# Where a halved LayerNorm's weight chunk is split, and the order of its statistics and rows

### What does this kernel compute?

```python
def layer_norm(x, g, b):
    mu = jnp.mean(xf, -1, keepdims=True)
    var = jnp.mean(jnp.square(xf - mu), -1, keepdims=True)
    return ((xf - mu) * lax.rsqrt(var + LN_EPS) * g + b)

xp = layer_norm(DN_ALPHA * xp + mp, ln_mix_g[i], ln_mix_b[i])     # mp: the mixer's output
xp = layer_norm(DN_ALPHA * xp + jnp.square(jax.nn.relu(xp @ w1)) @ w2, ln_ffn_g[i], ln_ffn_b[i])
# the 8 sample tokens (xs) the same
```

### Which lines change?

The low part of the fourth chunk behind six halved norms goes from GpSimd to VectorE, which makes it behind its last row (`low_of(fourth)`); `by_dve` lists these chunks so that the waits count the right semaphore, and GpSimd skips them. `first_stats` handles one half, and the second half's come after the first half's last statistics, except in the S5 layer's gated norm, where the first half's last statistics come after two instead of five eighths of the second half of the last tile. The load of ScalarE's table for the logarithm goes ahead of the last rows' squares. VectorE makes the first half's last two low parts before the second half's first two rows, not behind them, and TensorE takes the second half's first rounded row ahead of the first half's last low part.

```diff
@@ -387,7 +387,9 @@
         tn += MIX_CHUNKS[kind] + MLP_TILES
     CHUNKS = cn
     L = len(kinds)
-    by_dve = [(y["c"] + (AHEAD + 1 if y["i"] else 0), y["c"] + AHEAD + 4 * HEADS) for y in plan if y["kind"] == 0]
+    by_dve = [(y["c"] + (AHEAD if y["i"] else 0), y["c"] + AHEAD + 4 * HEADS) for y in plan if y["kind"] == 0]
+    by_dve += [(y["c"] + AHEAD, y["c"] + AHEAD + 1) for y in plan if y["kind"] == 1]
+    by_dve += [(y["cm"] + AHEAD, y["cm"] + AHEAD + 1) for y in plan]
     y5 = plan[kinds.index(2)]
     by_dve.append((y5["c"] + AHEAD - 2 * KT, y5["c"] + AHEAD + 2 * KT))
 
@@ -595,7 +597,6 @@
                 if y["i"]:
                     pool.wait_ge(chunk_done, y["c"])
                     load_masks()
-                    low_at(y["c"] + AHEAD)
                 pool.wait_ge(lvl_ready, 9 * 8 * (y["j"] + 1))
                 split(mixA, splits(y["i"], 1))
                 tail = y["c"] + 32
@@ -660,7 +660,10 @@
 
             for half in range(2):
                 c0 = y["cm"] + 32 * half
-                with pool.Fori(0, HHALF // 4) as i:
+                if half == 0:
+                    for c in range(1, 4):
+                        low_at(c0 + c + AHEAD)
+                with pool.Fori(1 - half, HHALF // 4) as i:
                     for c in range(4):
                         low(i * 4 + (c0 + c + AHEAD), (c0 + c + AHEAD) % SPL, (c0 + c + AHEAD) % RAW)
                 c1 = c0 + HHALF
@@ -748,7 +751,8 @@
                         act.activation(side(xh[:, m, :], h), row, ACT.Identity, bias=shift).then_inc(xh_ready, 1)
                     act.activation(side(x[:, m, :], h), row, ACT.Identity, bias=shift).then_inc(x_ready, 1)
 
-            act.preload_act_table_set("natural_log_exp_and_others")
+            if other_half is not None:
+                act.preload_act_table_set("natural_log_exp_and_others")
             mean_square(0)
             deviation(0)
             if other_half is not None:
@@ -1292,6 +1296,8 @@
                     high_at(tail + m + AHEAD)
                     if m < KT - 1:
                         squares(ln, tile_out, ttail + m + 1, m)
+                        if m == KT - 2:
+                            act.preload_act_table_set("natural_log_exp_and_others")
                     else:
                         last_square(ln, 0, ttail + m)
             if y["kind"] == 1:
@@ -1350,6 +1356,8 @@
                                 act.wait_ge(rot_stored[a], 16 * ((KT - 1 - a) // 3 + 1))
                         if m < KT - 1 or not halved(ln + 1):
                             squares(ln + 1, tile_out, t1 + m + 1, m)
+                            if m == KT - 2 and halved(ln + 1):
+                                act.preload_act_table_set("natural_log_exp_and_others")
                         else:
                             last_square(ln + 1, 0, t1 + m)
                         if feeds_s5(ln + 1):
@@ -1426,7 +1434,7 @@
                 ins = dve.scalar_tensor_tensor(out, side(x[:, KT - 1, :], h), ALPHA, src, ALU.mult, ALU.add)
             ins.then_inc(half_out if h == 0 else tile_out, 1)
 
-        def norm_halves(ln, y, second):
+        def norm_halves(ln, y, second, fourth):
 
             p0 = passes[ln]
 
@@ -1441,6 +1449,8 @@
 
                 for m in ms:
                     row, gain = side(lw[:, NORM_ROWS[m % 4], :], h), lnp[:, 2 * (ln % 2), y["i"], m:m + 1]
+                    if h and m < 2:
+                        low_part(0, KT - 2 + m)
                     if m == 0:
                         dve.wait_ge(var_ready, p0 + h + 1)
                     if m >= 4:
@@ -1451,8 +1461,6 @@
                     dve.scalar_tensor_tensor(row, row, gain, side(rstd, h), ALU.mult, ALU.mult).then_inc(norm_ready, 1)
                     if m >= 2:
                         low_part(h, m - 2)
-                    elif h:
-                        low_part(0, KT - 2 + m)
 
             def low_part(h, m):
 
@@ -1472,6 +1480,8 @@
             rows(1, range(KT))
             low_part(1, KT - 2)
             low_part(1, KT - 1)
+            if fourth is not None:
+                low_of(fourth)
 
         def norm(ln, y):
 
@@ -1956,9 +1966,9 @@
                     residual(tail + m, ttail + m, m, "whole")
                 last_residual(tail + KT - 1, ttail + KT - 1, "whole", ln, 0)
             if y["kind"] == 2:
-                norm_halves(ln, y, lambda: last_gated(1))
+                norm_halves(ln, y, lambda: last_gated(1), y["cm"] + AHEAD)
             else:
-                norm_halves(ln, y, lambda: last_residual(tail + KT - 1, ttail + KT - 1, "whole", ln, 1))
+                norm_halves(ln, y, lambda: last_residual(tail + KT - 1, ttail + KT - 1, "whole", ln, 1), y["cm"] + AHEAD)
             for half in range(2):
                 t1 = y["tm"] + 24 * half
                 g1 = HHALF * (2 * y["i"] + half)
@@ -1987,7 +1997,8 @@
                     if half and feeds_s5(ln + 1):
                         low_of(end[0] + AHEAD)
             if halved(ln + 1):
-                norm_halves(ln + 1, y, lambda: last_residual(*end, "second", ln + 1, 1))
+                norm_halves(ln + 1, y, lambda: last_residual(*end, "second", ln + 1, 1),
+                            plan[y["i"] + 1]["c"] + AHEAD if y["i"] < L - 1 else None)
             else:
                 norm(ln + 1, y)
 
@@ -2090,11 +2101,12 @@
                     remaining(0, k - 1)
                 if k == 1:
                     last_stats(ln, 1, T - 1)
-            remaining(0, KT - 1)
             for k in range(KT - 2):
                 rounded(1, k)
                 if k:
                     remaining(1, k - 1)
+                else:
+                    remaining(0, KT - 1)
             remaining(1, KT - 3)
             for one in tiles:
                 rounded(1, KT - 2, [one])
@@ -2102,14 +2114,12 @@
                 remaining(1, KT - 2, [one])
                 remaining(1, KT - 1, [one])
 
-        def first_stats(ln):
+        def first_stats(ln, h):
 
             pe.wait_ge(sum_ready, ln + 1)
-            for h in range(2):
-                pe.matmul(mb[:, h, 0:NH2], ones_mean[:], side(rsum, h), start=True, stop=False)
+            pe.matmul(mb[:, h, 0:NH2], ones_mean[:], side(rsum, h), start=True, stop=False)
             pe.wait_ge(sq_added, 7 * (ln + 1))
-            for h in range(2):
-                pe.matmul(mb[:, 2 + h, 0:NH2], ones_mean[:], side(rsq, h), start=True, stop=False)
+            pe.matmul(mb[:, 2 + h, 0:NH2], ones_mean[:], side(rsq, h), start=True, stop=False)
 
         def last_stats(ln, h, T):
 
@@ -2126,8 +2136,9 @@
         def last_tile(ln, n, T, hi, lo, k0, start):
 
             chunk(low_count(n), n % SPL, T, hi, lo, k0, start, True, hs=(0,)).then_inc(half_done, 1)
-            first_stats(ln)
+            first_stats(ln, 0)
             last_stats(ln, 0, T)
+            first_stats(ln, 1)
             chunk(low_count(n), n % SPL, T, hi, lo, k0, start, True, hs=(1,)).then_inc(chunk_done, 1)
 
         def stats(ln, ready, n):
@@ -2558,10 +2569,11 @@
                 n, T = c0 + 2 * KT - 1, t0 + 2 * KT - 1
                 pe.wait_ge(tile_out, T - 1)
                 chunk(low_count(n), n % SPL, T, xh, xl, 0, True, True, hs=(0,)).then_inc(half_done, 1)
-                first_stats(ln)
-                chunk(low_count(n), n % SPL, T, xh, xl, 0, True, False, ks=range(5), hs=(1,))
+                first_stats(ln, 0)
+                first_stats(ln, 1)
+                chunk(low_count(n), n % SPL, T, xh, xl, 0, True, False, ks=range(2), hs=(1,))
                 last_stats(ln, 0, None)
-                chunk(low_count(n), n % SPL, T, xh, xl, 0, False, True, ks=range(5, KT), hs=(1,)).then_inc(chunk_done, 1)
+                chunk(low_count(n), n % SPL, T, xh, xl, 0, False, True, ks=range(2, KT), hs=(1,)).then_inc(chunk_done, 1)
             else:
                 pair(tail, ttail, splits(y["i"], 1), (KT - 1,) if y["kind"] == 0 else range(KT))
                 for m in range(2, KT - 1):
```

### What did one profiled run look like?

How to read it: one execution, slowest core, us unless ns; L and a number is a source line. 1 busy time by engine, 2 the same in 40 slices (tenths; PEclk the granted TensorE clock), 3 DMA queues, 4 the chain that set the end, 5 groups by cost and what they waited for, 6 DMA issues and landing times.

```text
span 2891.5 us, 55402 instructions
## 1 busy us (share of the span) xinstructions
PE 2765.4 (96%) x22280; PEld 2689.3 (93%) x22280; DVE 1568.3 (54%) x2553; ACT 1075.1 (37%) x1751; POOL 882.8 (31%) x457
## 2 busy tenths in 40 slices
PE   7999899999999999999996999999999998999997
PEld 7999899999978999999995898999989998999997
DVE  5555475062335643888698748416155555670542
ACT  4555442122431344422225435212255554521222
POOL 1000344445333225444310113444520001544442
PEclk9999899999989999999997999999999999999998
DMA  4333223332244442334257432333233332232322
GB/s 161 98 103 98 67 82 90 92 92 90 73 123 136 157 150 63 103 97 144 80 190 234 146 97 79 93 89 95 88 103 95 99 104 68 80 102 88 95 87 66
DMA packets 129477, 303.47 MB, mean 105 GB/s; under 512 B 11570, under 2 KB 61362, under 8 KB 129178
## 3 DMA queue, kind: packets, MB, share of 16 engines
q1 hardware_dynamic: 75552, 226.72, 26.1%
q10 hardware_dynamic: 48346, 54.71, 5.8%
q0 software_dynamic: 5408, 19.66, 1.9%
HBM read 266.88 MB, written 36.79 MB: 105 GB/s over the span
## 4 chain that ended last, share of the span: by engine, by line
PE 43%; DVE 6%; ACT 2%; issue 1%; DMA 1%; ACTq 0%; SPq 0%; DVEq 0%
PE lp L2012 12%; PE lp L2014 12%; PE lp L2013 12%; PE mb L2178 1%; DVE pqb L1494 1%; DVE pqb L1620 1%; DVE wl L1627 1%; PE mb L2497 1%; DVE xl L1463 1%; DVE lw L1448 1%; PE lp L2510 1%; PE lp L2527 0%; DVE lw L1451 0%; PE mb L2195 0%; PE lp L2037 0%
## 5 line engine op out<-in xcount | busy, mean ns | idle before, releaser
L2012 PE MATMUL lp<-xh,wh 128*128 128x260 f32 x3712 | 1075.1, 290 | 7.2 <-ACT lw L932 2.1
L2014 PE MATMUL lp<-xh,wl 128*128 128x260 f32 x3712 | 1052.1, 283 | 0.0
L2013 PE MATMUL lp<-xl,wh 128*128 128x260 f32 x3712 | 1049.2, 283 | 0.0
L548 POOL TENSOR_TENSOR wl<-raw,wh 128x1024 fp32r<-128x1024 f32 x291 | 720.9, 2478 | 937.3 <-ACT wh L691 525.5
L2012 PEld LDWEIGHTS lp<-xh,wh 128*128 128x128 f32 x3712 | 702.7, 189 | 26.3 <-issue 14.9
L2013 PEld LDWEIGHTS lp<-xl,wh 128*128 128x128 f32 x3712 | 702.3, 189 | 0.6
L2014 PEld LDWEIGHTS lp<-xh,wl 128*128 128x128 f32 x3712 | 701.7, 189 | 0.0
L2012 PE MATMUL lp<-hh,wh 128*128 128x260 f32 x2048 | 578.9, 283 | 0.0
L2014 PE MATMUL lp<-hh,wl 128*128 128x260 f32 x2048 | 578.6, 283 | 0.0
L2013 PE MATMUL lp<-hl,wh 128*128 128x260 f32 x2048 | 576.8, 282 | 0.0
L2012 PEld LDWEIGHTS lp<-hh,wh 128*128 128x128 f32 x2048 | 385.4, 188 | 0.1
(11 more groups left out here) (379 smaller groups left out, 3468.8 us busy)
## 6 DMA issues: line engine op xcount, KB each, us to landing
raw<-in_wstream SPq DMA_DIRECT2D x389, 512.0 KB, 3.6
s<-in_s_in ACTq DMA_DIRECT2D x16, 512.0 KB, 4.5
vb<-hg_v ACTq DMA_DIRECT2D x16, 512.0 KB, 4.8
out_hg_s<-s ACTq DMA_DIRECT2D x16, 512.0 KB, 3.3
pg<-in_kpages POOLq DMA_DIRECT2D x16, 512.0 KB, 5.9
pg<-in_vpages POOLq DMA_DIRECT2D x16, 512.0 KB, 5.0
s_q<-pqb ACTq DMA_DIRECT2D x8, 640.0 KB, 6.9
qn<-s_q SPq DMA_DIRECT2D x7, 640.0 KB, 5.7
```

Source lines behind the costliest of these rows:

```text
L548: pool.tensor_tensor(wl[:, s, :], raw[:, r_, :], wh[:, s, :].bitcast(F32), ALU.subtract).then_inc(w_low, 1)
L2012: pe.matmul(bank(T, h), wh[:, slot, w], hi[:, k0 + k, t], start=first, stop=False)
L2013: pe.matmul(bank(T, h), wh[:, slot, w], lo[:, k0 + k, t], start=False, stop=False)
L2014: ins = pe.matmul(bank(T, h), wl[:, slot, w], hi[:, k0 + k, t], start=False, stop=last)
```

### How long did it take before?

| | before |
|---|---|
| median of 3 runs | 2900.68 us (2893.25 to 2901.9) |
| profiled execution | 2893.38 us, span 2891.5 us |
| PE busy | 2765.4 us (96%) |
| DVE busy | 1568.3 us (54%) |
| ACT busy | 1075.1 us (37%) |
| POOL busy | 882.8 us (31%) |
| mean granted TensorE clock | 0.979 |

### What did the forecast say?

TensorE bounds the kernel, running dry at norms where rows arrive too slowly. Five norms of 2.17 + 0.4 = 13 us, gated norm 0.8, kernel end and attention norm 1 to 2: about 15 off 2900.7, so 2885 us, range 2876 to 2894.

### Did it help?

Faster: a run takes 0.61% less time than it did.

The changed kernel took 2875.84 us as a median of 8 runs (2871.89 to 2883.74), beside 2896.97 us for the kernel before (2888.66 to 2902.49, 8 runs). The ratio is 0.9939, with an interval of 0.9921 to 0.9957: about 17.7 us less, 12.5 to 22.9 by the interval. Faster was forecast, by about 15 us counted from 2900.7.

What follows compares the result with a forecast made beforehand.

Steps and rivals of the forecast that it cites:

- The main cause: Second half-norm of the last layer's mixer: GpSimd's fourth-chunk low part makes a VectorE subtraction take 2.59 us, usually 0.42.
- The size of the stall: VectorE's row chain at each affected norm, about five: 2.59 - 0.42 = 2.17 us back.
- The norm behind the attention layer's mixer: The attention layer's norm, put together with the end of the kernel: 1 to 2 us gained.
- The earlier statistics: Each affected norm: first half's statistics two matmuls earlier and table load ahead give 0.3 to 0.5 us more.
- The gated norm: Gated norm, where TensorE waits 1.9 us for its first row: some 0.8 us more gained.
- The order of the last low part: Second half-norm: new order removes the first 0.58 us wait; mostly the same chain as the stall, so not added.
- The fear of the 1.23 us: VectorE's 1.23 us delay fourth chunk and first hidden tiles, second half's first row 0.8 us later: 2913 us; slower 0.04.
- The total: Whole kernel: about 15 us off 2900.7, predicted 2885 us; faster 0.78, within 0.3% 0.18.
- the 0.4 us of the sum: Statistics and table load as counted in the sum, beside 2.17 us at each of five norms.

### Why was the prediction right?

**The main cause.** GpSimd's split of the next product's fourth weight chunk (the making of its low part) ran in the middle of VectorE's row operations at six norms, and each time a VectorE subtraction that takes 0.42 us took 2.59 to 2.63. VectorE's rows pace TensorE there, so TensorE stood still. In what follows, a norm's stage is the stretch from the 60th matmul ahead of the next product's first row to the first matmul of its fourth tile. With that split alone moved to VectorE behind the rows, the stage lost 2.14 to 2.17 us at each of the four norms where the granted clock is equal, and the kernel took 0.9957 of the time (0.9929 to 0.9984), some 12.4 us less. The whole change took 0.9939 (0.9921 to 0.9957), some 17.7 us less. With everything but that move the kernel took 0.9999 (0.9977 to 1.0020). With GpSimd making the split behind the rows the stall was gone too, at 0.9960 (0.9942 to 0.9979). So it was the overlap in time that cost, not the engine.

**The size of the stall.** It was forecast as 2.59 - 0.42 = 2.17 us a norm, and measured as that. But it was counted at five norms, from a sum of waits (14.7 us) divided by one norm's share (2.8 us). The trace before has the long subtraction at six, at 400.1, 776.9, 1166.6, 1761.4, 2138.3 and 2512.5 us; the list of these subtractions (ns: min/median/max) gives it away by its maximum:

```profile
L1463 DVE TENSOR_TENSOR xl<-x,xh x96: 420/423/2632, 386.1 to 2518.2; 128x260 fp32r<-128x260 f32 x96
```

Counting the long operations themselves would have given 13.0 us from this term, not 10.9. The norm behind the attention layer's mixer, put at 1 to 2 us together with the end of the kernel, has the stall like the others: its stage lost 2.33 us (32.26 to 29.93). From the hundredth-last matmul to its end the kernel lost 0.46 us more (30.78 to 30.32).

**The earlier statistics.** The first half's statistics two matmuls earlier, with ScalarE's table loaded ahead, were forecast as another 0.3 to 0.5 us a norm. With these two alone, the stage gained 0.13 and 0.17 us behind mixers 4 and 2, and 0.44 and 0.52 behind MLP 3 and mixer 1. The first row does start earlier everywhere. In the last mixer's norm the time from the first half's residual to the first multiply fell from 2495.99 - 2491.33 = 4.66 us to 2477.39 - 2473.25 = 4.14 with the change, 0.52 less; behind MLP 3 the first multiply came 0.87 us earlier in the stage. But VectorE's order has the residual of the last tile's second half behind two rows, and that waits for TensorE's own work: VectorE now stands idle ahead of it for 0.26 us at the last mixer and 0.34 behind MLP 3, where there was no idle time. With statistics and table alone this residual came 0.17 us earlier in the stage at the last mixer and 0.46 behind MLP 3, and 0.52 at mixer 1, where it waits for nothing: about what each norm gained. So the step that failed, at two norms, is that the whole chain moves with its start. A head start holds only as far as the next wait. Why TensorE gets there later behind mixers 2 and 4 than behind MLP 3 was not tested.

**The gated norm.** It was forecast to gain 0.8 us out of a wait of 1.9 us for "its first row". With statistics and table alone, its stage gained 1.07 us, near the forecast, but from another wait. The 1.9 us are the wait for a later row, behind two loads of ScalarE's tables (1.28 us each, at 1749.76 and 1751.58 in the trace before), and they are still 1.9. The first row's wait was another line of the same list:

```profile
PE lp L2039 <- ACT lw L1273: 3.2, 1, 3.2
```

With the change it is 2.1 us. The forecast came out near by luck: the wrong line was read.

**The order of the last low part.** The new order of rows was expected to remove one wait of 0.58 us, but was left out of the sum, as that wait lies in the same chain as the stall. It did remove the wait, which stands at five norms without it, but two kernels that differ only in this order have stages within 0.04 us of each other where the clock agrees. Right.

**The fear of the 1.23 us.** The strongest way to slower was that VectorE's split, which takes 1.23 us, delays the fourth chunk. It ends 0.72 us ahead of need (2499.37 against 2500.09), so it doesn't show.

**The total.** The six stages together lost 15.4 us in the profiled executions (200.84 to 185.46), and about 15 were forecast. That they agree so well is in part luck: a stall in a sixth norm that was not counted stands against statistics that gave less than the 0.4 us of the sum at two norms, and the stages at MLP 1 and at the gated norm hold different stretches of lower clock. By stages the split's move alone gave 12.5 us and the other parts 2.9 more. The spans differ by 20.8, so 5.4 us arose elsewhere, 0.46 of them at the end of the kernel, and most of the rest not by the change. In the stretch ahead of the last tile of the first mixer's output, where the two kernels do the same work, the trace before and the trace after read (window; its length; PE's busy time and count; granted clock; DMA share; GB/s):

```profile
30.00:352.60 322.60, 308.85 (x2505) 0.97 0.31 92
```
```profile
30.00:348.40 318.40, 305.78 (x2504) 0.98 0.31 93
```

That is 4.2 us ahead of any effect of the change. The mean granted clocks of the whole executions run the same way, before, after and with the statistics and table alone:

```profile
core 0: 2891.5 us, clock 0.979
```
```profile
core 0: 2870.7 us, clock 0.982
```
```profile
core 0: 2894.0 us, clock 0.977
```

Outside the six stages, the span moved by -5.4 us with the change, by +6.2 with statistics and table alone and by -9.5 with all but the move of the fourth chunk's split (2880.9 us at a clock of 0.982). Medians move too: the kernel before took 2896.97 us in 8 runs and 2891.29 in 25 others. The ranges of the two ratios (0.9921 to 0.9957 for the whole change, 0.9929 to 0.9984 for the split's move alone) overlap, so the time alone does not tell these two kernels apart. Two profiles of this kernel can't be subtracted to find 2 us a norm; stages between the same matmuls can. Whether shorter waits also spare some low-clock stretches stays open: the stretch at MLP 1 before is gone after, but one is added at the gated norm (granted clock 0.95 before, 0.90 after over that stage).

### What carries over to other kernels?

Where an operation with a steady duration now and then takes several times as long, look at what the other engines do in just that stretch, count such operations over the whole trace, and move the neighbour in time before thinking of moving it to another engine. A head start on a chain is worth only what the next wait on it lets through, so look for that wait in the engine's program order. Compare short gains by stages between the same instructions, not by spans, when the granted clock of the executions differs.

### What did the runs show of the hardware that was not expected?

The VectorE subtraction did not merely run slower beside GpSimd: it seems to have stood still until GpSimd was done. In the last mixer's norm of the kernel before it began at 2512.50 and ended at 2515.09, and GpSimd's split ended at 2514.81, 0.28 us before that. With GpSimd's split behind the rows, a hidden tile's square began at 2505.26 and ended at 2507.11, 0.55 us behind the end of the split at 2506.56. The VectorE multiply that began at 2512.10, 0.06 us ahead of the split, kept its 0.49 us, while that split took 2.65 us instead of the 2.37 to 2.39 that two others took with no row subtraction beside them. The profile counts such standing as VectorE's busy time, and the lines of the held subtractions name no wait for GpSimd.

It is not only subtractions with two inputs: in the trace of the changed kernel a cast with one input (128x520) takes 0.43 us at 2500.26 and 2.39 at 2504.49, where a split runs from 2504.07 to 2506.60. Nor is it rare. Of the 128 subtractions that make the low parts of the MLP's hidden tiles at least half are held, before the change and after, and TensorE's list of waits names none of them (ns: min/median/max, after):

```profile
L1985 DVE TENSOR_TENSOR hl<-lw,hh x128: 699/2682/2882, 402.0 to 2760.9; 128x520 f32 x128
```

The Trainium skill describes such standing, in "SBUF — State Buffer", section "SBUF: two separate sides": VectorE and GpSimd share a pair of ports that one of them holds for a whole instruction while the other "fully blocks", and the one that starts first gets it. This case's trace agrees for VectorE, with 2.59 us against 0.42 for the one that came second, and 0.49 unchanged for the one that came first. For GpSimd as the second it shows less: the split ran beside the multiply for 0.43 us and took only 0.26 to 0.28 us longer. In the section "Who interferes with whom" of the same page the Trainium skill limits this to VectorE instructions with two inputs in SBUF beside GpSimd instructions that read SBUF, and to VectorE instructions in a two-port mode; the long subtractions here (xl from x and xh, beside wl from raw and wh) are a pair of the first kind.
